# Interleaving the last two column chunks of the output projection with the routing of a hybrid decoder layer

## The chip, the cores and the metric

The kernel runs on one NeuronCore of a Trainium2 chip. The metric is the device time of one execution in microseconds; the median of three runs before the change is 1849.28 us (1847.2 to 1850.42).

## The reference, cut to what matters

One decoder layer for 1024 prompt tokens and 32 sample tokens (1056 in all, width 1024). An mLSTM branch and a windowed attention branch are merged, and then:

```
x = x + mixed @ w_out                       # output projection, 1024 x 1024
hx = rmsnorm(x, norm_ffn)
g_logits = hx @ w_group + b_group           # 4 groups
e_logits = hx @ w_router + b_router         # 32 experts, 8 in each group
grp = argmax(g_logits); top 2 experts in the group; gate = softmax(top2) * p_group
each expert: (silu(xb @ w_gate[e]) * (xb @ w_up[e])) @ w_down[e], on the tokens sent to it
x = x + weighted sum of the two experts; final rmsnorm
```

A token's place in its expert's block of 128 rows is its rank among the tokens that chose this expert, so the routing of all tokens has to be finished before the first expert can gather its rows.

## The kernel before, in words

Five instruction streams are written out by hand and meet at semaphores: PE (TensorE), ACT (ScalarE), DVE (VectorE), POOL (GpSimd) and SP (which issues most DMAs). Each engine works its own stream in program order. Every fp32 product is made of three passes on split operands (`three`, lines 778 to 782): a high and a low part of the activations (aTh, aTl) and of the weights (whi, wlo). ACT writes the high part of a weight chunk (`split_hi`, line 1336), DVE the low part (`split_lo`, line 1749).

The output projection works in four column chunks c = 0 to 3 of 256 columns (CW), and in each chunk over nine token tiles t = 0 to 8 (NT = 9; the last has 32 tokens). One such step is a token group: 24 matmuls, 8 depth tiles by three passes (`token_group`). Groups use two PSUM banks ZB[0] and ZB[1] in turn, and DVE adds each to the residual x2 (line 2256, semaphore o_ev). A tile is complete when its group of chunk 3 is added. From there, for each tile, a chain runs through all the engines:

- ACT squares the row and sums it (line 1641), DVE scales the sum (msq, line 2266), POOL raises it to -1/2 (line 2550), DVE writes the normed row h2 (line 2279), and POOL stores it to h2_scratch (line 2555).
- PE transposes h2 (`normed`, line 787, eight 128x128 transposes), ACT copies the transposes out of PSUM to h2T (line 1336), and PE multiplies them by the router weights (`logits`, line 1186, semaphore n_lg).
- DVE picks the group and the two experts (`top_two`, lines 2208 to 2235, semaphore r_t at its end), a chain of some 15 small dependent instructions.
- PE counts the earlier tokens of each expert (`ranks`, lines 1196 and 1197, semaphore r_r, into the spare columns of a ZB bank), DVE reads the rank out and builds one-hot matrices (`rank`, lines 2241 to 2246, semaphore r_o), and PE turns them into the table of rows (`placed`, line 1203).

In chunk 3, PE's order in step t is: group (3, t), ranks(t-4), normed(t-1), logits(t-2), placed(t-4). Chunks 0 to 2 carry no routing. The loop of chunk 3 runs four steps longer than there are tiles (t = 9 to 12) to bring the last tiles through. DVE's order in step t is: residual of (3, t), rank(t-4), msq(t), top_two(t-3), h2(t), with the low part of the first expert's gate weights at t = 2. ACT's order in step t is: square(t), which waits for the residual of tile t, and then the copy h2T(t-1); at t = 2 and t = 8 the high part of an expert's weights comes between the two.

After the last tile, DVE builds the index tables (`tables`, lines 2284 to 2291), POOL gathers the first expert's rows from h2_scratch (line 2572), and the 32 experts follow, each with 3 MB of weights. SP issues the next weights of the experts (line 709) once all of h2 is written and x2 is stored.

Of the kernel before, what the change touches and what calls it, by code (L numbers as in the profile page):

```python
# [19 lines left out]
ALU = mybir.AluOpType  # L20
# [54 lines left out]
def build(nc, x_prompt, x_sample, state_C, state_n, state_m, cache_k, cache_v, w_in, b_if, norm_mix,  # L75
# [30 lines left out]
    with ctx:  # L106
# [136 lines left out]
        with s4:  # L243
# [5 lines left out]
            with s4a:  # L249
# [9 lines left out]
                wr = b4("wr", [128, KT, NGRP + NE])  # L259
                rb = b4("rb", [128, 36])  # L260
                LG = b4("LG", [128, NT, 8])
                LE = b4("LE", [128, NT, NE])
# [6 lines left out]
                A = b4("A", [128, NT, NE])  # L269
                Ac = b4("Ac", [128, NT + 1, NE])  # L270
# [9 lines left out]
            with s4k:  # L280
                k4 = lambda n, s, dt=F32: alloc(s4k, n, s, dt)
                k4("padk", [128, (TOP - 3584 - KEEP) // 4])
# [10 lines left out]
                scr = k4("scr", [128, NE])  # L293
                sl = k4("sl", [128, 4, 2 * NT])
# [256 lines left out]
        def RB(t):  # L551
            return ZB[t % 2][:, CW:CW + NE]
# [20 lines left out]
        def _(sp):  # L573
# [112 lines left out]
            sp.wait_ge(mx_lo, NG)  # L686
            sp.dma_start(gF[:, :], norm_ffn.to_broadcast([128, D])).then_inc(ld_r, 16)
            with nc.allow_non_contiguous_dma(reason="36 columns"):
                sp.dma_start(wr[:, :, 0:NGRP], w_group[0].rearrange("(k p) n -> p k n", p=128)).then_inc(ld_r, 16)
                sp.dma_start(wr[:, :, NGRP:NGRP + NE], w_router[0].rearrange("(k p) n -> p k n", p=128)).then_inc(ld_r, 16)  # L690
            sp.dma_start(rb[:, 0:NGRP], b_group.to_broadcast([128, NGRP])).then_inc(ld_r, 16)
            sp.dma_start(rb[:, NGRP:NGRP + NE], b_router.to_broadcast([128, NE])).then_inc(ld_r, 16)
# [5 lines left out]
            for t in range(NT):  # L698
                sp.wait_ge(o_ev, 3 * NT + t + 1)
                sp.dma_start(x2_d[tok(t), :], x2[0:rows(t), t, :]).then_inc(st_x, 16)  # L700
# [72 lines left out]
        def _(pe):  # L773
# [406 lines left out]
            def logits(u):  # L1180
# [4 lines left out]
                for k in range(KT):  # L1185
                    mm = pe.matmul(pq[0:rows(u), 0, 0:NGRP + NE], h2T[u % 2][:, k, 0:rows(u)], wr[:, k, :],
                                   start=(k == 0), stop=(k == KT - 1))
                mm.then_inc(n_lg, 1)

            def ranks(u):  # L1190

                pe.wait_ge(r_t, u + 1)
                pe.wait_ge(o_ev, min(3 * NT + u + 4, 4 * NT))
                if u >= 2:
                    pe.wait_ge(r_o, u - 1)
                pe.matmul(RB(u), C("ustrict"), A[:, u, :], start=True, stop=False)
                pe.matmul(RB(u), onesf[:, :], Ac[:, u, :], start=False, stop=True).then_inc(r_r, 1)

            def placed(u):

                pe.wait_ge(r_o, u + 1)
                for k in range(2):
# [5 lines left out]
            for c in range(4):  # L1208
                for t in range(NT + 4 if c == 3 else NT):
                    q = NT * c + t  # L1210
                    if t < NT:
                        if q >= 2:
                            pe.wait_ge(o_ev, q - 1)
                        else:
                            pe.wait_ge(q_ev, 47 + q)
                        if t == 0:
                            pe.wait_ge(w_lo, W(N_WO + c))
                        if c == 0:
                            pe.wait_ge(mx_lo, -(-min(128 * (t + 1), T) // NC))
                        if c == 3 and t >= 5:  # L1220
                            pe.wait_ge(r_o, t - 4)
                        token_group(c % 2, t, ZB[q % 2]).then_inc(o_mm, 1)
                        if t == NT - 1:
                            pe.wait_ge(o_mm, q + 1)
                            pe.sem_inc(w_use, 1)  # L1225
                    if c < 3:
                        continue
                    if t >= 4:
                        ranks(t - 4)
                    if t < NT:  # L1230
                        if t >= 1:
                            normed(t - 1)
                        if t >= 2:
                            logits(t - 2)
                        if t >= 4:
                            placed(t - 4)
                    else:
                        if t <= NT + 1:
                            logits(t - 2)
                        placed(t - 4)  # L1240
                        if t == NT:
                            normed(t - 1)
            pe.wait_ge(n_lc, NT)
            pe.matmul(pq[:, 0, 64:64 + NE], onesf[:, :], Ac[:, NT, :], start=True, stop=True).then_inc(r_p, 1)
# [53 lines left out]
            pe.wait_ge(r_v, R_OVT)  # L1298
# [5 lines left out]
            down(NE - 1, 1, P_OVER - 1)  # L1304
            any_ = pe.value_load(ovt[0:1, 0, 0:1], min_val=0, max_val=1)
# [22 lines left out]
        def _(act):  # L1328
# [304 lines left out]
            for c in range(3):  # L1633
                split_hi(N_WO + c + 1, (c + 1) % 2, (c + 1) % 2, lds(N_WO + c + 1))
            for t in range(NT + 1):
                if t < NT:
                    n = rows(t)
                    act.wait_ge(o_ev, 3 * NT + t + 1)
# [4 lines left out]
                if t == 2:  # L1643
                    split_hi(N_MOE, 0, 0, lds(N_MOE))
                if t == NT - 1:
                    split_hi(N_MOE + 1, 1, 1, lds(N_MOE + 1))
                if t >= 1:
# [8 lines left out]
                    i_.then_inc(n_tc, 1)  # L1656

# [83 lines left out]
        def _(ve):  # L1741
# [446 lines left out]
            ve.memset(LG[:, :, :], -3e38)  # L2188
            ve.memset(LE[:, :, :], 0.0)
            ve.memset(onesf[:, :], 1.0)  # L2190
            ve.memset(Ac[:, 0, :], 0.0)
# [12 lines left out]
            def top_two(t):  # L2204
# [3 lines left out]
                ve.tensor_tensor(LG[0:n, t, 0:NGRP], pq[0:n, 0, 0:NGRP], rb[0:n, 0:NGRP], ALU.add)  # L2208
                ve.tensor_tensor(LE[0:n, t, :], pq[0:n, 0, NGRP:NGRP + NE], rb[0:n, NGRP:NGRP + NE], ALU.add
                                 ).then_inc(n_lc, 1)  # L2210
# [22 lines left out]
                ve.tensor_tensor(A[:, t, :], O[:, 0, t, :], O[:, 1, t, :], ALU.add)  # L2233
                ve.drain()
                ve.tensor_tensor(Ac[:, t + 1, :], Ac[:, t, :], A[:, t, :], ALU.add).then_inc(r_t, 1)

            def rank(t):

                ve.wait_ge(r_r, t + 1)
                for k in range(2):  # L2240
                    ve.tensor_tensor_reduce(out=scr[:, :], in0=RB(t), in1=O[:, k, t, :], scale=1.0, scalar=0.0,
                                            op0=ALU.mult, op1=ALU.add, accum_out=rk[:, k, t:t + 1])
                    ve.tensor_scalar(OB[t % 2][:, k, :], O[:, k, t, :], vt[:, k, t:t + 1], None, ALU.mult)
                    ve.drain()
# [4 lines left out]
            for c in range(4):  # L2249
                for t in range(NT + 4 if c == 3 else NT):  # L2250
                    q, n = NT * c + t, rows(t)
                    if t < NT:
                        ve.wait_ge(*LX2(t))
                        ve.wait_ge(o_mm, q + 1)
                        xc = x2[0:n, t, c * CW:(c + 1) * CW]
                        ve.tensor_tensor(xc, xc, ZB[q % 2][0:n, 0:CW], ALU.add).then_inc(o_ev, 1)
                    if c < 3:
                        if t == 1:
                            n_ = N_WO + c + 1
                            split_lo(n_, n_ % 2, n_ % 2)  # L2260
                        continue
                    if t >= 4:
                        rank(t - 4)
                    if t < NT:
# [436 lines left out]
```

## Time and profile before

| | |
|---|---|
| device time, median of 3 | 1849.28 us |
| device time of the profiled execution | 1847.37 us |
| its span (first to last instruction) | 1845.5 us |
| PE busy | 1695.3 us (92%) |
| DVE busy | 886.5 us (48%) |
| ACT busy | 712.1 us (39%) |
| DMA, mean | 148 GB/s |
| mean granted clock of TensorE | 0.964 of full |

"Busy" counts the time in which an engine has an instruction in work. The granted clock is the share of TensorE's full speed that the chip allows; 1.00 is 2.4 GHz, 0.50 is 1.2 GHz. Times in the rows further down are microseconds from the start of the span. The routing lies between about 1371 and 1466 us.

### The profile page before, as it was taken

Reading aid. Unit: us, or ns where it says so; the run is one execution under the profiler, and the core shown is the slowest. Engines: PE = TensorE matmul, PEld = TensorE weight load, DVE = VectorE, ACT = ScalarE, POOL = GpSimd, SP = SyncE. Lnnn points to the kernel's source line nnn. Section 1 sums busy time; section 2 is a strip of 40 time slices with the busy share of each in tenths; the row PEclk is TensorE's granted clock in tenths of the full one; section 3 lists DMA queues with packets and bytes.
Section 4 is the critical chain, followed back from the end, with each engine's and each line's share of the span. In section 5 each row is a group of like instructions: output and inputs, shape, how many; then the busy total and the mean of one; then the engine's idle time right before and its main releaser. Section 6 shows DMA issues by size and latency. Waiting matters only on the chain.

```text
span 1845.5 us, 31817 instructions
## 1 busy us (share of the span) xinstructions
PE 1695.3 (92%) x12303; PEld 1570.7 (85%) x12304; DVE 886.5 (48%) x1770; ACT 712.1 (39%) x1234; POOL 229.8 (12%) x241
## 2 busy tenths in 40 slices
PE   5999999999999999999999979999998499999980
PEld 3998998999989999888888769999998499999870
DVE  5532223123123110555566632344326689898867
ACT  5423223222232222334444432222112278888762
POOL 3001002001002135100000000000001122333320
PEclk8999999999999999999999989999998599999995
DMA  6033303404215325232222232224213489999987
GB/s 190 24 95 101 118 24 110 131 9 155 78 37 172 126 83 171 76 109 68 69 68 69 87 118 88 88 68 175 84 59 137 153 323 377 369 372 375 363 303 283
DMA packets 141571, 272.46 MB, mean 148 GB/s; under 512 B 36068, under 2 KB 106988, under 8 KB 129132
## 3 DMA queue, kind: packets, MB, share of 16 engines
q1 hardware_dynamic: 105088, 210.70, 32.9%
q0 software_dynamic: 16880, 40.27, 6.2%
q10 hardware_dynamic: 19488, 19.87, 3.2%
q8 instruction: 83, 1.36, 0.3%
q14 instruction: 32, 0.26, 0.0%
HBM read 223.16 MB, written 65.51 MB: 156 GB/s over the span
## 4 chain that ended last, share of the span: by engine, by line
PE 75%; DMA 11%; DVE 7%; issue 3%; ACT 3%; DVEq 1%; SPq 0%; POOL 0%; ACTq 0%; POOLq 0%
PE pb L780 19%; PE pb L781 18%; PE pb L782 18%; DMA stage<-in_w_gate_e 8%; DVE wlo L1749 2%; PE pq L1118 2%; PE pw L1094 2%; PE pq L854 2%; PE pw L871 2%; DMA stage<-ys_scratch 1%; PE pw L780 1%; PE pb L1104 1%; PE pw L782 1%; PE pw L781 1%; ACT whi L1336 1%
## 5 line engine op out<-in xcount | busy, mean ns | idle before, releaser
L780 PE MATMUL pb<-aTh,wlo 128*128 128x352 f32 x1152 | 384.9, 334 | 18.1 <-DVE aTl L2148 8.3
L780 PE MATMUL pb<-whi,aTl 128*128 128x256 f32 (+1 forms) x1296 | 376.0, 290 | 3.9 <-PE pb L782 2.7
L782 PE MATMUL pb<-aTh,whi 128*128 128x352 f32 x1152 | 371.1, 322 | 0.0
L781 PE MATMUL pb<-aTl,whi 128*128 128x352 f32 x1152 | 371.0, 322 | 0.0
L781 PE MATMUL pb<-wlo,aTh 128*128 128x256 f32 (+1 forms) x1296 | 366.8, 283 | 0.0
L782 PE MATMUL pb<-whi,aTh 128*128 128x256 f32 (+1 forms) x1296 | 364.4, 281 | 0.0
L780 PEld LDWEIGHTS pb<-aTh,wlo 128*128 128x128 f32 x1152 | 217.3, 189 | 48.2 <-issue 34.1
L780 PEld LDWEIGHTS pb<-whi,aTl 128*128 128x128 f32 (+1 forms) x1296 | 233.8, 180 | 17.0 <-issue 8.3
L1749 DVE TENSOR_TENSOR wlo<-stage,whi 128x2048 fp32r<-128x2048 f32 x74 | 169.2, 2287 | 148.0 <-ACT whi L1336 147.7
L782 PEld LDWEIGHTS pb<-whi,aTh 128*128 128x128 f32 (+1 forms) x1296 | 235.0, 181 | 0.9
L781 PEld LDWEIGHTS pb<-wlo,aTh 128*128 128x128 f32 (+1 forms) x1296 | 233.5, 180 | 2.0
L781 PEld LDWEIGHTS pb<-aTl,whi 128*128 128x128 f32 x1152 | 217.9, 189 | 0.0
L782 PEld LDWEIGHTS pb<-aTh,whi 128*128 128x128 f32 x1152 | 217.5, 189 | 0.0
L1336 ACT ACTIVATE whi<-stage 128x2048 fp32r<-128x2048 f32 x74 | 141.4, 1911 | 66.2 <-PEq L1225 46.2
L1749 DVE TENSOR_TENSOR aTl<-stg,aTh 128x2048 fp32r<-128x2048 f32 x64 | 146.2, 2284 | 14.9 <-ACT aTh L1336 14.9
L1336 ACT ACTIVATE aTh<-stg 128x2048 fp32r<-128x2048 f32 x64 | 121.9, 1919 | 14.3 <-DMA stg<-in_w_up_e 9.6
L1564 ACT ACTIVATE Sm<-Sm,nmx 128x257 f32<-128x257 f32 x128 | 64.3, 504 | 122.3 <-DVE nmx L2075 122.3
L780 PE MATMUL pw<-whi,xl 128*128 128x256 f32 x256 | 74.2, 290 | 2.5 <-DVE xl L2393 2.5
L780 PE MATMUL pw<-aTh,xl 128*128 128x256 f32 x256 | 73.1, 286 | 0.3 <-DVE aTl L1749 0.3
L782 PE MATMUL pw<-whi,xh 128*128 128x256 f32 x256 | 72.7, 284 | 0.0
L781 PE MATMUL pw<-wlo,xh 128*128 128x256 f32 x256 | 72.6, 284 | 0.0
L782 PE MATMUL pw<-aTh,xh 128*128 128x256 f32 x256 | 71.7, 280 | 0.0
(391 smaller groups left out, 2686.7 us busy)
## 6 DMA issues: line engine op xcount, KB each, us to landing
stg<-in_w_down_e SPq DMA_DIRECT2D x32, 1024.0 KB, 14.3
stage<-in_w_in SPq DMA_DIRECT2D x30, 1024.0 KB, 5.3
stage<-in_w_gate_e SPq DMA_DIRECT2D x16, 1024.0 KB, 14.7
stage<-in_w_up_e SPq DMA_DIRECT2D x16, 1024.0 KB, 14.7
stg<-in_w_gate_e SPq DMA_DIRECT2D x16, 1024.0 KB, 15.0
stg<-in_w_up_e SPq DMA_DIRECT2D x16, 1024.0 KB, 15.0
zg_scratch<-go ACTq DMA_DIRECT2D x48, 176.0 KB, 1.8
sgt<-zg_scratch SPq DMA_DIRECT2D x16, 528.0 KB, 3.6
```

Source lines behind the costliest of these rows:

```text
L780: pe.matmul(out, ll, rh, start=first, stop=False)
L781: pe.matmul(out, lh, rl, start=False, stop=False)
L782: return pe.matmul(out, lh, rh, start=False, stop=last)
L854: mm = pe.matmul(qc, qT[:, d, tok(c)], Ce[:, d, :], start=(d == 0), stop=(d == 1))
L871: mm = pe.matmul(pw[:, d, 0:MD + 1], kw[c % 2][:, d * 128:(d + 1) * 128], v1[:, c, :], start=True, stop=True)
L1094: mm = pe.matmul(pw[:, e, 0:256], qTs[lo:lo + AD, u, :], kd[lo:lo + AD, u // 4, :, :].rearrange("p s t -> p (s t)"), start=True, stop=True)
L1104: mm = pe.transpose(AB[u % 2][:, (2 * e + half) * 128:(2 * e + half + 1) * 128], Sm[u % 2][:, e, half * 128:(half + 1) * 128], ident)
L1118: mm = pe.matmul(pq[lo:lo + AD, gp, j * 128:(j + 1) * 128], vv[:, gp * 128 + lo:gp * 128 + lo + AD], PTs[u % 2][:, 2 * e + half, :], start ...
L1336: return act.activation(out, in_, ACT.Copy, scale=scale)
L1564: i_ = act.activation(Sm[u % 2][:, e, :], Sm[u % 2][:, e, :], ACT.Exp, bias=nmx[:, h:h + 1], accum_out=den[:, h:h + 1])
L1749: ve.tensor_tensor(WL[sl], stg[st][:, :], WH[sl].bitcast(F32), ALU.subtract).then_inc(w_lo, 1)
```

## The change

Chunks 0 and 1 stay as they are. Chunks 2 and 3 are no longer worked one after the other but in pairs: PE makes (2,0), and then for t = 0 to 8 the groups (2, t+1) and (3, t) with the routing work of earlier tiles between and behind them. PE's order in step t is now: group (2, t+1), placed(t-3), normed(t-1), group (3, t), ranks(t-2), logits(t-1). Behind the last tile stand placed(6), normed(8), logits(8), ranks(7), placed(7), ranks(8), placed(8).

DVE's order in step t is now: residual of (3, t), rank(t-2), msq(t), h2(t), top_two(t-1), residual of (2, t+2); at the end rank(7), top_two(8), rank(8). ACT's order in step t is: square(t), two small copies `valued`(t-2), the copy h2T(t-1). `valued` is the product that DVE made in `rank` (line 2243), moved to ACT; it waits for the end of top_two of its tile (r_t). The high parts of the first expert's gate and up weights move on ACT from t = 2 and t = 8 to the step t = 9 (between valued(7) and the copy h2T(8)) and behind valued(8); their low parts move on DVE behind the tables and behind the first x_low.

Further edits: one add instead of two takes the logits out of PSUM (LL holds LG and LE side by side, and the router product is 40 columns wide instead of 36); the two choices of a token are counted side by side (64 columns) instead of through their sum A, which goes; rank reads out with two wider instructions; two memsets of LG and LE shrink to the last tile; the loads of the router weights wait for a small memset; PE waits for the overflow flag behind the experts instead of ahead of them.

```diff
+            def mixed(c, t):
+                q = GO(c, t)
+                if q >= 2:
+                    pe.wait_ge(o_ev, q - 1)
...
+                if q % 2 == 1 and c >= 2 and t >= 4:
+                    pe.wait_ge(r_o, t - 3 if c == 2 else NT - 3)
+                token_group(c % 2, t, ZB[q % 2]).then_inc(o_mm, 1)
...
+            mixed(2, 0)
+            for t in range(NT):
+                if t + 1 < NT:
+                    mixed(2, t + 1)
+                if t >= 3:
+                    placed(t - 3)
+                if t >= 1:
+                    normed(t - 1)
+                mixed(3, t)
+                if t >= 2:
+                    ranks(t - 2)
+                if t >= 1:
+                    logits(t - 1)
+            placed(NT - 3)
+            normed(NT - 1)
+            logits(NT - 1)
+            for t in range(NT - 2, NT):
+                ranks(t)
+                placed(t)
...
+            def valued(u):
+                act.wait_ge(r_t, u + 1)
+                if u >= 2:
+                    act.wait_ge(r_r, u)
+                for k in range(2):
+                    i_ = copy(OB[u % 2][:, k, :], O[:, k, u, :], scale=vt[:, k, u:u + 1])
+                i_.then_inc(r_a, 1)
             for t in range(NT + 1):
                 if t < NT:
-                    act.wait_ge(o_ev, 3 * NT + t + 1)
+                    act.wait_ge(o_ev, GO(3, t) + 1)
...
-                if t == 2:
+                if t >= 2:
+                    valued(t - 2)
+                if t == NT:
                     split_hi(N_MOE, 0, 0, lds(N_MOE))
-                if t == NT - 1:
-                    split_hi(N_MOE + 1, 1, 1, lds(N_MOE + 1))
                 if t >= 1:
                     u = t - 1
                     act.wait_ge(n_tr, u + 1)
...
+            valued(NT - 1)
+            split_hi(N_MOE + 1, 1, 1, lds(N_MOE + 1))
...
-            ve.memset(LG[:, :, :], -3e38)
-            ve.memset(LE[:, :, :], 0.0)
+            ve.memset(wr[:, :, NGRP:8], 0.0)
+            ve.memset(rb[:, NGRP:8], -3e38).then_inc(init_v, 1)
...
+            for t in range(NT):
+                residual(3, t)
+                if t >= 2:
+                    rank(t - 2)
...
+                if t >= 1:
+                    top_two(t - 1)
+                if t + 2 < NT:
+                    residual(2, t + 2)
+            rank(NT - 2)
+            top_two(NT - 1)
+            rank(NT - 1)
```

## Rows read from the trace of the kernel before

**Rows 1.** The page: its first line
```profile
span 1845.5 us, 31817 instructions
```

**Rows 2.** Windows: length, busy (count) of PE, PEld, DVE, ACT, POOL, clock, DMA, GB/s
```profile
1345.50:1371.60 26.10, 25.81 (x216) 25.41 (x216) 5.98 (x11) 1.84 (x1) 0.00 (x0) 1.00 0.13 42
1371.60:1431.20 59.60, 52.20 (x400) 50.41 (x400) 34.34 (x138) 17.80 (x31) 8.18 (x15) 0.91 0.33 133
1500.00:1780.00 280.00, 274.17 (x1984) 256.49 (x1983) 251.85 (x230) 231.97 (x227) 90.91 (x55) 1.00 0.98 368
```

**Rows 3.** Chain that ended last, warm step t = 5: start us, us, what
```profile
1403.93 0.44 PE pq L1203 x4
1404.37 0.20 PE pb L780
...
1407.18 0.13 PE pb L782
```

**Rows 4.** Timeline, all engines, same step: start us, us, engine line op, [idle before]
```profile
1407.41 0.42 DVE L2256 TENSOR_TENSOR x<-x,pb 128x256 f32<-128x256 f32 x1 [1.00 <-PE pb L782]
1407.50 1.07 PE L787 MATMUL pb<-cst,h 128*128 128x128 f32 x8
1407.86 1.06 ACT L1641 ACTIVATE junk<-x 128x1024 f32<-128x1024 f32 x1 [5.41 <-DVE x L2256]
1408.92 1.07 ACT L1336 ACTIVATE h2T<-pb 128x512 f32<-128x512 f32 x2
1409.12 0.15 DVE L2208 TENSOR_TENSOR LG<-pq,rb 128x4 f32<-128x4 f32 x1
1409.51 1.95 PE L1186 MATMUL pq<-wr,h2T 128*128 128x36 f32 x16 [0.94 <-DVE LE L2209]
1412.83 0.19 DVE L2235 TENSOR_TENSOR Ac<-Ac,A 128x32 f32<-128x32 f32 x1
```

**Rows 5.** Timeline, first tile of chunk 3, from residual to transposes
```profile
1374.85 0.42 DVE L2256 TENSOR_TENSOR x<-x,pb 128x256 f32<-128x256 f32 x1 [2.99 <-PE pb L782]
1378.74 1.09 PE L787 MATMUL pb<-cst,h 128*128 128x128 f32 x8 [1.15 <-DVE h L2279]
```

**Rows 6.** Timeline, start of the tail
```profile
1431.34 0.41 DVE L2256 TENSOR_TENSOR x<-x,pb 32x256 f32<-32x256 f32 x1 [0.82 <-PE pb L782]
1431.97 1.07 PE L787 MATMUL pw<-cst,h 128*128 128x128 f32 x8
1432.84 1.89 ACT L1336 ACTIVATE whi<-stage 128x2048 fp32r<-128x2048 f32 x1
1434.63 1.05 ACT L1336 ACTIVATE h2T<-pw 128x512 f32<-128x512 f32 x2
1439.20 2.18 DVE L2243 TENSOR_SCALAR OB<-O,vt 128x32 f32<-128x32 f32 x1
1439.48 1.86 POOL L2591 MEMSET xg<- 128x1024 f32 x2
```

**Rows 7.** Timeline, end of the tail
```profile
1459.45 0.19 DVE L2235 TENSOR_TENSOR Ac<-Ac,A 128x32 f32<-128x32 f32 x1
1461.93 0.48 DVE L2246 TENSOR_SCALAR OR<-cst,rk 128x128 f32<-128x128 f32 x2 [0.31 <-issue]
1463.57 0.25 DVE L2284 TENSOR_SCALAR emp<-pq,big 128x32 f32<-128x32 f32 x1 [1.16 <-PE pq L1203]
1465.02 0.23 ACT L1702 ACTIVATE ge<-ge 128x36 f32<-128x36 f32 x1 [10.15 <-DVEq L2303]
1465.62 2.75 POOL L2572 DMA_INDIRECT xg<-h_scratch,idx  x1 [24.27 <-DVEq L2303]
```

**Rows 8.** Windows again: clock in chunk 3, and the DMA queues in the tail
```profile
1392.00:1398.50 6.50, 6.50 (x32) 6.50 (x32) 3.49 (x14) 0.21 (x1) 0.61 (x2) 0.50 0.23 93
1412.50:1415.75 3.25, 3.25 (x17) 3.25 (x17) 1.61 (x3) 0.00 (x0) 0.00 (x0) 0.50 0.02 5
1451.00:1465.00 14.00, 6.23 (x32) 5.48 (x29) 8.16 (x50) 3.86 (x3) 0.00 (x0) 0.50 0.01 2
```

More of the change, by code:

```diff
@@ L549, in build, with GO @@
         R_IDX, R_WGT, R_OVT, R_OVER = 1, 2, 3, 4
-        def RB(t):
-            return ZB[t % 2][:, CW:CW + NE]
+        RB = ZB[1][:, CW:CW + 2 * NE]
+        PAIRS = [(2, 0)] + [(c, t + 3 - c) for t in range(NT - 1) for c in (2, 3)] + [(3, NT - 1)]
+        def GO(c, t):
+            return NT * c + t if c < 2 else 2 * NT + PAIRS.index((c, t))
         def PG(e):
@@ L1206, in placed @@
                     mm.then_inc(r_p, 1)
[L1208 to L1222, printed above, removed]
-                        if t == NT - 1:
[L1224 to L1242, printed above, removed]
@@ new lines, in _ @@
+            for c in range(2):
+                for t in range(NT):
+                    mixed(c, t)
+            mixed(2, 0)
[11 more added lines that the diff above has]
+                    logits(t - 1)
@@ new lines, in residual @@
+            def residual(c, t):
+                q, n = GO(c, t), rows(t)
+                ve.wait_ge(*LX2(t))
+                ve.wait_ge(o_mm, q + 1)
+                xc = x2[0:n, t, c * CW:(c + 1) * CW]
+                ve.tensor_tensor(xc, xc, ZB[q % 2][0:n, 0:CW], ALU.add).then_inc(o_ev, 1)
+            for c in range(2):
+                for t in range(NT):
+                    residual(c, t)
+                    if t == 1:
+                        n_ = N_WO + c + 1
+                        split_lo(n_, n_ % 2, n_ % 2)
@@ new lines, in _ @@
+            split_lo(N_WO + 3, (N_WO + 3) % 2, (N_WO + 3) % 2)
+            residual(2, 0)
+            residual(2, 1)
+            for t in range(NT):
+                n = rows(t)
+                residual(3, t)
+                if t >= 2:
+                    rank(t - 2)
+                ve.wait_ge(n_sq, t + 1)
+                ve.tensor_scalar(msq[0:n, t:t + 1], ssum[0:n, t:t + 1], 1.0 / D, EPS, ALU.mult, ALU.add
+                                 ).then_inc(n_ms, 1)
+                if t == 0:
+                    ve.wait_ge(ld_r, 80)
+                ve.wait_ge(n_rs, t + 1)
+                if t >= 2:
+                    ve.wait_ge(n_tr, t - 1)
+                    ve.wait_ge(st_h[t % 2], 16 * (t // 2))
+                ve.scalar_tensor_tensor(out=h2[t % 2][0:n, :], in0=x2[0:n, t, :], scalar=rstd[0:n, t:t + 1],
+                                        in1=gF[0:n, :], op0=ALU.mult, op1=ALU.mult).then_inc(n_h, 1)
+                if t >= 1:
+                    top_two(t - 1)
+                if t + 2 < NT:
+                    residual(2, t + 2)
@@ L2300, in _ @@
             dv, xv_, pg, nm = (r1[:, k, :] for k in range(2, 6))
+            tot, ov, incl = (cnt[:, k, :] for k in range(3))
+            ve.wait_ge(r_p, 2)
+            ve.tensor_copy(sc2[:, 0, :, :], pq[:, 0, 64:64 + 2 * NE].rearrange("p (k e) -> p k e", k=2))
             ve.tensor_tensor(ge[:, :, :], LG[:, :, 0:NGRP], m8[:, :, 0:1].to_broadcast([128, NT, NGRP]), ALU.subtract)
@@ L2304, in _ @@
             ve.nop().then_inc(r_v, 1)
-            split_lo(N_MOE + 1, 1, 1)
-            ve.wait_ge(r_p, 2)
-            tot, ov, incl = (cnt[:, k, :] for k in range(3))
-            ve.tensor_copy(tot, pq[:, 0, 64:64 + NE])
+            split_lo(N_MOE, 0, 0)
+            ve.tensor_tensor(tot, sc2[:, 0, 0, :], sc2[:, 0, 1, :], ALU.add)
             ve.drain()
```

107 lines of the change are left out of this document (43 added, 64 removed).

## The prediction

> **What bounds the kernel now.** I read the page first [rows 1], then windows over the stages [rows 2], then the chain that ended last inside chunk 3 [rows 3], and last the timeline of all engines over one tile [rows 4] and over the two ends of the routing [rows 5 to 7].
>
> The windows show three kinds of time. Chunk 2 is 26.1 us of plain matmuls for nine token groups, with PE at 25.8 us busy and the clock at 1.00 [rows 2]: 26.1 / 9 = 2.90 us for a group. Chunk 3 has the same nine groups and takes 59.6 us [rows 2]; the 33.5 us more are routing work and waits. The tail, from the end of the last group, 0.10 us ahead of its residual at 1431.34 [rows 6], to the first gather at 1465.62 [rows 7], is 34.4 us in which the last tiles pass through the chain one by one. The experts behind it keep the DMA queues at 0.98 and PE at 274 of 280 us [rows 2]; the change leaves their loop alone, so they start earlier or later and last as long.
>
> A warm step of chunk 3 is 7.5 us from group to group: group 2.94 us (1404.37 to 1407.31 [rows 3]), ranks 0.2 us (1407.31 to 1407.50), eight transposes and a wait until 1409.51, logits 1.95 us [rows 4], placed 0.44 us [rows 3]. top_two holds DVE from 1409.12 to 1413.02, 3.9 us [rows 4]. The reader should note one order in [rows 4]: the copy h2T starts at 1408.92, directly behind the square of the tile whose residual has just been added (1407.86 plus 1.06). ACT works its stream in order, so this copy can't start before the current group is done. Before, nobody waits for it: logits(t-2) read a copy made one step earlier.
>
> **Step one: the new order puts that copy on PE's path.** After, step t ends with group (3, t), ranks(t-2), logits(t-1). logits(t-1) needs the copy h2T(t-1), which stands on ACT behind square(t), which waits for the residual of group (3, t), the one just finished. So in every step PE stands still from the end of ranks until this chain is through. From the end E of group (3, t): residual starts at +0.10 and the square at +0.55 (1407.86 against 1407.31 [rows 3, 4]), the copy could follow at +1.61, the two small copies of `valued` come first, then 1.07 us of copy [rows 4] and about 0.1 us of semaphore. The two small copies are not in the trace; the nearest row is an ACT operation of 36 columns, 0.23 us [rows 7], so together they cost 0.2 us (overlapped) to 0.5 us, and I take 0.4. Logits starts at E + 3.2 us; ranks fills 0.3 of it, and 2.9 us are lost. What is queued behind it is all of PE: the next pair of groups, and with them every later tile.
>
> The Trainium skill has a price for `valued`: "ScalarE: Activation LUTs", section What ACT_TABLE_LOAD costs, gives 186 ns and 0.833 ns for each element, and 93 ns more for a scale read from a pointer, with 93 ns of overlap between two. An estimate by that page is 0.43 us for the pair; no row of before shows such an operation.
>
> A full step is then 3.2 + logits 1.95 + group 2.90 + placed 0.44 + transposes 1.07 + group 2.90 = 12.5 us at full clock. DVE has room: counted from E it has rank at +0.9 to +2.1, msq, POOL, h2 done at +4.2, waits for logits at +5.2, top_two without the second add and the sum A (3.6 us) to +8.8, residual to +9.2. DVE is late for nothing; PE and the copy make the period.
>
> **Step two: the schedule at full clock.** Chunk 2 still starts at 1345.5 [rows 2]. Four groups, (2,0), (2,1), (3,0), (2,2), end at 1357.1; the low weights of chunk 3 (2.3 us of DVE) now lie beside (2,0) and (2,1). The first h2 is ready 3.9 us after its residual (1374.85 to 1378.74 [rows 5]), here 1358.2; transposes and (3,1) bring E1 = 1362.2. logits(0) has no `valued` ahead: 2.8 + 1.95, then 2.90 + 1.07 + 2.90, E2 = 1373.8. Five periods of 12.5 give E7 = 1436.3, and the last step has only one group: 3.2 + 1.95 + 0.44 + 1.07 + 2.90 = 9.6, E8 = 1445.9. Before, E8 is 1431.24. The pairs cost +14.6 us.
>
> **Step three: the clock.** In chunk 3 before, the granted clock is 0.50 for 6.5 us and for 3.25 us [rows 8]; both begin behind a gap in which PE has had transposes, waits and the narrow router and one-hot products between two groups. Such a stretch costs half its length, 3.3 and 1.6 us. Before has five such gaps (behind the groups of tiles 3 to 7; the warm one above runs from 1407.31 to the next group, 4.6 us), and two lost the clock. After, seven gaps (behind (3,1) to (3,7)) last 4.8 to 5.1 us, and they are emptier: 2.9 us of standing still and the 36-column product, while the transposes lie elsewhere. I take five of seven at 2.0 to 2.4 us, less where the slow stretch falls beside the waiting: +10 us. The bounds are 0 (none) and 7 x 3.3 = 23 us.
>
> **Step four: the tail.** From E8: ranks(6) and rank(6) on DVE until +2.2, msq, POOL, h2(8) at +4.3; ACT's square, `valued`(6) and copy give logits(7) at +3.2 to +5.2. top_two(7) runs from +5.3. It meets POOL's memsets of xg, which stand behind the last h2 store; beside them a DVE operation of about 0.24 us took 2.18 us before [rows 6], so I add 1.4 us: +10.3. Now ACT: `valued`(7), the high part of the expert's gate weights 1.89 us, and only then the copy h2T(8), +13.1. (That a finished transpose waits behind such a split is seen before: transposes end at 1433.04, the copy starts at 1434.63 with the end of whi [rows 6].) logits(8) +14.3, ranks(7) +15.4, rank(7) +16.6, top_two(8) +20.2, ranks(8) +21.4, rank(8) +22.6, placed(8) +23.7. From top_two to placed before is 1459.64 to 1463.5, 3.9 us [rows 7], against 3.5 here. From there to the gather 2.1 us (1463.5 to 1465.62 [rows 7]): +25.8, and 0.7 for logits(7) at the low clock: 26.5. Before it is 34.4: -7.9 us. The DMAs that SP issues behind the last h2 move with it; the queues stand idle for 14 us ahead of the gather (share 0.01 [rows 8]), so the 4 MB still fit.
>
> **Edits at nothing.** The split of the first expert's gate weights falls into DVE's wait for the gathered rows (before, the up weights lay there); the up weights come behind x_low, where DVE otherwise waits for PE's first product; if that cover went, 2.3 us. One add instead of two and the sum A are counted in 3.6. The smaller memsets bring -0.2 us ahead of the first residual. Forty instead of 36 router columns: logits is timed by its weight loads, 0 to +0.1 us a tile, inside the rounding.
>
> **Sum.** +14.6 + 10 - 7.9 - 0.2 = +16.5 us. The profiled execution took 1847.37 us for a span of 1845.5 [rows 1]; after, about 1863.9. The median of the runs shown is 1.9 us above that execution: 1849.3 + 16.5 = 1865.8; I say 1866.
>
> **The rivals.**
> A, the pairs cover the routing: if logits found its copy ready, a period would be 9.6 us, E8 = 1445.9 - 7 x 2.9 = 1425.6, and with the shorter tail the sum is -5.6 - 7.9 - 0.2 = -14, some 1835. For it: PE and DVE both have the room. Against it: the order on ACT [rows 4]. It decides at one point, whether the copy h2T(t-1) is done before group (3, t) ends. 0.09.
> B, the stall is there, but the clock holds: +14.6 - 7.9 - 0.2 = +6.5, 1856. For it: three of five gaps before kept the clock. 0.24.
> C, the clock falls in every gap and stays low over two groups: +14.6 + 23 - 7.9 - 0.2 = +29.5, 1879. 0.09. The Trainium skill, "TensorE: Matmul & The Clock Gate", section HAM oscillation — how this bites in real kernels, says that a loop in which TensorE idles long enough between bursts is throttled anew in each iteration. By that rule C would be the time; the trace shows it for two gaps of five [rows 8].
> D, the tail doesn't shrink, since the last two tiles still pass the chain in turn with ACT's split between them: +14.6 + 10 - 0.2 = +24, 1874. Against it: before, four tiles stood in that queue, now two. 0.05.
>
> **How the numbers follow.** The forecast has 0.53, with its own range 1859 to 1873. About 0.2%, 3.7 us, is what a measurement of this kernel can tell. Faster is A: 0.09. Within 0.2% is the low edge of B, with a shorter tail than I worked out: 0.04. Slower: 0.87. The range 1852 to 1875 leaves out A and most of C.
>
> **What would show it.** In the profile after: PE idle of 2.5 to 3 us ahead of the logits in each step, released by ACT's h2T copy; groups in pairs with a period of 12 to 15 us; chunks 2 and 3 together about 110 us against 85.7; from the last group to the first gather 25 to 28 us; the granted clock at 0.50 in several places of the pairs; the experts' window unchanged in length. The prediction is wrong if logits isn't released by the copy, if the period is under 10 us, or if the experts' stage changes by more than 2 us.

## The result and the profile after

The kernel after takes 1866.59 us (median of four, 1864.89 to 1868.91), the kernel before 1848.24 us on the same chip (1846.68 to 1850.42). The ratio is 1.0099, 95% interval 1.0086 to 1.0112: slower by 18.3 us. The prediction said 1866, within 1852 to 1875. Two executions of later kernels, one of each, took over 3400 us and are left out of every median and range below.

The profiled execution of after took 1864.89 us. First the page's first line, then three windows (columns as in [rows 2]): both last column chunks, the tail up to the first gather, and a stretch of the experts.

```profile
span 1863.2 us, 31802 instructions
...
1346.40:1459.05 112.65, 91.77 (x656) 88.56 (x656) 43.49 (x169) 20.36 (x43) 8.17 (x15) 0.86 0.20 80
1459.05:1483.74 24.69, 12.14 (x66) 11.05 (x66) 10.95 (x58) 10.50 (x16) 3.44 (x5) 0.55 0.53 202
1518.00:1798.00 280.00, 275.98 (x1990) 257.95 (x1989) 252.78 (x230) 233.06 (x228) 88.94 (x55) 1.00 0.98 369
```

The span is 17.7 us longer than before [rows 1]. Chunk 2 starts at 1346.4, 0.9 us later than in before (1345.5 [rows 2]). The two chunks take 112.65 us against 85.7 [rows 2]: +26.9. The tail takes 24.7 us against 34.4 [rows 6, 7]: -9.7. The experts' window is as full as before (PE 275.98 against 274.17 us, DMA share 0.98 in both [rows 2]). So the first gather is 18.1 us later (1483.74 against 1465.62 [rows 7]). From there to the end of the span it is 379.5 us against 379.9: nothing behind the gather wins or loses.

What a step looks like now stands in the timeline of after, all engines, step t = 5 (columns as in [rows 4]); it answers to [rows 4].

```profile
1418.76 0.39 PE L1202 MATMUL pb<-Ac,onesf 128*128 128x64 f32 x2
1418.86 0.42 DVE L2277 TENSOR_TENSOR x<-x,pb 128x256 f32<-128x256 f32 x1 [3.70 <-PE pb L786]
1419.32 1.06 ACT L1663 ACTIVATE junk<-x 128x1024 f32<-128x1024 f32 x1 [11.15 <-DVE x L2277]
1420.38 0.52 ACT L1349 ACTIVATE OB<-O,vt 128x32 f32<-128x32 f32 x2
1420.80 1.05 ACT L1349 ACTIVATE h2T<-pb 128x512 f32<-128x512 f32 x2
1421.91 1.98 PE L1190 MATMUL pq<-wr,h2T 128*128 128x40 f32 x16 [2.76 <-ACT h2T L1349]
1423.72 0.43 PE L784 MATMUL pb<-whi,aTl 128*128 128x256 f32 x1
...
1427.34 0.28 PE L786 MATMUL pb<-whi,aTh 128*128 128x256 f32 x1
```

The reader is to see the staircase: residual, square, the two small copies of `valued`, the copy h2T, logits. PE stands still for 2.76 us in the middle of it, and the row names who ends the wait. ACT itself had been idle for 11.15 us before the square: the copy isn't late because ACT is loaded but because of its place in ACT's order. The last two rows show the clock: the same 256-column product takes 0.43 us right behind the logits and 0.28 us from 1427.34 on.

The same wait, summed over the routing (view of the waits of after; who waited for whom, us in total, times, longest):

```profile
PE pq L1190 <- ACT h2T L1349: 22.7, 8, 4.3
```

### The profile page after: what moved, and what is told of

It is laid out like the page before. It is cut to its first block, busy times and chain, and to the rows that moved or that the text cites. A ratio compares the mean times of both kernels' runs of the same rounds, so it can differ in the third digit from the quotient of the medians.

```text
span 1863.2 us, 31802 instructions
## 1 busy us (share of the span) xinstructions
PE 1707.0 (92%) x12303; PEld 1580.6 (85%) x12304; DVE 881.0 (47%) x1737; ACT 715.9 (38%) x1252; POOL 227.4 (12%) x241
## 4 chain that ended last, share of the span: by engine, by line
PE 76%; DMA 10%; DVE 6%; ACT 3%; issue 3%; DVEq 1%; SPq 0%; POOL 0%; ACTq 0%; POOLq 0%
PE pb L784 19%; PE pb L785 18%; PE pb L786 18%; DMA stage<-in_w_gate_e 7%; DVE wlo L1773 2%; PE pq L1122 2%; PE pw L1098 2%; PE pq L858 1%; PE pw L875 1%; PE pw L784 1%; PE pw L786 1%; PE pw L785 1%; DMA stage<-ys_scratch 1%; PE pq L1190 1%; PE pb L1108 1%
## 5 line engine op out<-in xcount | busy, mean ns | idle before, releaser
L784 PE MATMUL pb<-whi,aTl 128*128 128x256 f32 (+1 forms) x1296 | 380.3, 293 | 3.3 <-PE pb L786 2.4
## 6 DMA issues: line engine op xcount, KB each, us to landing
stage<-in_w_gate_e SPq DMA_DIRECT2D x16, 1024.0 KB, 14.6
```

The source lines that it names most:

```text
L784: pe.matmul(out, ll, rh, start=first, stop=False)
```

## The experiments

There are two suspects, the copy's place in ACT's order and the pairing of the chunks, and beside them the clock, the `valued` copies and the memsets. Each was taken away alone.

**The copy ahead of the square.** In ACT's loop the block that copies h2T(t-1) moves from the end of step t to its beginning; all else is as after.

```diff
             for t in range(NT + 1):
+                if t >= 1: <wait for the transposes, copy h2T(t-1)>
                 if t < NT: <square of tile t>
                 if t >= 2: valued(t - 2)
                 if t == NT: split_hi(N_MOE, 0, 0, lds(N_MOE))
-                if t >= 1: <wait for the transposes, copy h2T(t-1)>
```

> The changed kernel with one edit on ACT: in each step the copy h2T(t-1) comes ahead of square(t) instead of behind square(t) and valued(t-2). The copy is then free as soon as the transposes are done and runs beside the group (3, t). My theory (PE stands still for the copy in every step): the period falls from 13.7 us to about 9.6 us, the last group ends near 1426 instead of 1459 us, the gaps in which the clock fell shrink from 5 to 2.3 us, and in the tail logits(8) no longer waits for the split of the gate weights; 1830 us, at most 1840. Rival one (DVE's chain of small operations sets the period, the copy is only the last waiter): the period stays above 12.5 us and the time at 1858 to 1868 us. Rival two (only the low clock costs, and PE keeps it with or without the wait): the wait ahead of logits goes, and the period falls by less than 2 us, 1852 us or more.

Measured: 1828.82 us (1825.98 to 1831.26), ratio to before 0.9895 (0.988 to 0.991). The timeline of this kernel, around one logits, and its window over the warm pairs:

```profile
1404.96 1.09 ACT L1349 ACTIVATE h2T<-pw 128x512 f32<-128x512 f32 x2 [4.29 <-PE pw L791]
1407.63 0.33 PE L1201 MATMUL pb<-O,cst 128*128 128x64 f32 x2
1408.02 1.93 PE L1190 MATMUL pq<-wr,h2T 128*128 128x40 f32 x16
1408.35 1.06 ACT L1673 ACTIVATE junk<-x 128x1024 f32<-128x1024 f32 x1 [2.30 <-DVE x L2277]
...
1372.00:1425.10 53.10, 51.64 (x445) 50.64 (x444) 31.14 (x137) 15.32 (x36) 6.50 (x12) 1.00 0.30 120
```

The copy is made at 1404.96, over 2 us before the group ends, and logits carries no wait. PE is busy for 51.64 of 53.10 us at a clock of 1.00; the squares stand 9.24 us apart (1399.11 to 1408.35) where after has 13.70. One move on ACT is worth 37.8 us, twice the loss: in the profiles 33.1 us of it lie in the two chunks (79.55 us instead of 112.65) and 5.1 in the tail (19.6 instead of 24.7). The changed kernel without the wait beats before by 20 us.

**`valued` back on DVE.** The two small copies go from ACT to the place in DVE's `rank` where they stood before.

```diff
-                if t >= 2: valued(t - 2)                       # ACT
+                    ve.tensor_scalar(OB[t % 2][:, k, :], O[:, k, t, :],
+                                     vt[:, k, t:t + 1], None, ALU.mult)   # DVE, in rank(t)
```

> The changed kernel with the two small copies valued(t-2) taken off ACT and made by DVE in rank, as before the change. They stand ahead of the copy h2T with 0.42 us (1379.28 to 1379.70 in the trace of after). My theory: every us ahead of the copy is a us of PE, so seven steps with 0.42 us each and the tail give 3 to 4 us back, 1863 us; DVE has the room. Rival (DVE sets the period): it gets slower, by 7 x 0.3 us, or doesn't change.

Measured: 1859.84 us (1858.35 to 1866.04), ratio 1.0058 (1.0045 to 1.0072), so 6.8 us less than after, where 3 to 4 were expected. The timeline of this kernel, one logits, and then ACT in the tail:

```profile
1423.37 1.98 PE L1190 MATMUL pq<-wr,h2T 128*128 128x40 f32 x16 [2.35 <-ACT h2T L1348]
...
1463.49 1.89 ACT L1348 ACTIVATE whi<-stage 128x2048 fp32r<-128x2048 f32 x1
...
1469.14 0.45 ACT L1348 ACTIVATE h2T<-pb 128x128 f32<-128x128 f32 x2 [3.76 <-PE pb L791]
```

The wait shrinks from 2.76 to 2.35 us and the period from 13.70 to 13.28 (squares at 1407.91 and 1421.19): 0.42 each, some 2.9 us in seven. That is the expected part. The rest is in the tail: `valued`(7) waits for top_two(7), and on ACT both the split `whi` and the copy h2T(8) stand behind it. With `valued` gone, the split runs at 1463.49, beside the slow logits(7), and h2T(8) waits only for its transposes; the tail takes 21.1 us instead of 24.7, 3.6 less. The profiled execution is the slowest of the five (1866.04 us): its clock was at 0.50 for 37.5 us of the two chunks, against 30.7 in after, and that hides the gain in its total.

**PE kept busy in the gap.** 20 products of 256 columns, whose results nobody reads, stand ahead of logits in steps 2 to 8.

```diff
                 if t >= 1:
+                    if 2 <= t < NT:
+                        for _ in range(20):
+                            pe.matmul(TB[t % 2][0][:, 0:256], aTh[:, 0, 0:128],
+                                      aTh[:, 0, 0:256], start=True, stop=True)
                     logits(t - 1)
```

> The changed kernel with the wait left as it is, but 20 idle matmuls of 256 columns (into a PSUM bank that the next transposes overwrite; nothing reads them) ahead of logits(t-1) in steps 2 to 8. They fill about 2.3 of the 2.9 us in which PE stands. My theory (the wait costs 2.9 us a step and the low clock another 1.7): the clock stays at 1.00 in the pairs, the period falls from 13.7 to about 12.1 us, and the time to 1855 us. Rival (the low clock is only seen beside the wait and costs nothing, because the slow group runs while others work): no change within 2 us. Second rival (the clock fell because of the narrow router products, not the wait): the clock still falls behind logits, and it is no faster.

Measured: 1857.03 us (1856.25 to 1857.5), ratio 1.0044 (1.0029 to 1.006). Timeline of one step of this kernel, and its window:

```profile
1414.45 2.64 PE L1249 MATMUL pw<-aTh 128*128 128x256 f32 x20
1414.82 1.06 ACT L1667 ACTIVATE junk<-x 128x1024 f32<-128x1024 f32 x1 [9.66 <-DVE x L2281]
1416.30 1.06 ACT L1353 ACTIVATE h2T<-pb 128x512 f32<-128x512 f32 x2
1417.41 1.98 PE L1190 MATMUL pq<-wr,h2T 128*128 128x40 f32 x16 [0.32 <-ACT h2T L1353]
...
1427.02 1.06 ACT L1667 ACTIVATE junk<-x 128x1024 f32<-128x1024 f32 x1 [9.66 <-DVE x L2281]
...
1373.00:1444.60 71.60, 69.39 (x586) 67.78 (x586) 30.92 (x132) 15.24 (x36) 6.50 (x12) 1.00 0.22 89
```

Useless work makes the kernel 9.6 us faster. The products lie inside the wait (logits still starts when the copy is done), and the granted clock stays at 1.00 for 71.6 us. The period of 12.20 us (1414.82 to 1427.02) is the step at full clock with the wait in it. What remains to the first experiment is 28 us. In the profiles 24.0 of it lie in the two chunks (103.55 us against 79.55): the standing still itself, and some 5 us for two stretches in which the clock still fell, behind the first gap, which has no filler, and ahead of the last group. The other 3.9 us are the tail.

**The tail alone.** Only in ACT's last step the copy h2T(8) goes ahead of `valued`(7) and the split.

```diff
-                if t >= 2: valued(t - 2)
-                if t == NT: split_hi(N_MOE, 0, 0, lds(N_MOE))
+                if 2 <= t < NT: valued(t - 2)
                 if t >= 1: <copy h2T(t-1)>
+            valued(NT - 2)
+            split_hi(N_MOE, 0, 0, lds(N_MOE))
```

> The changed kernel with one edit in ACT's last step alone: the copy h2T(8) comes ahead of valued(7) and of the high part of the gate weights. Everything up to the last group stays. My theory of the tail: logits(8) and ranks(7) are held by the copy behind the 1.9 us split (the copy starts at 1471.42 in after, the split at 1469.62, top_two(7) ended at 1469.1); with the copy done early, ranks(7) follows top_two(7) directly and the first gather comes 2.5 to 4 us earlier: 1863 us. Rival (the tail is set by DVE's top_two, rank, top_two in a row): no change within 1 us.

Measured: 1861.7 us (1859.28 to 1864.14), ratio 1.0071 (1.0057 to 1.0085): 4.9 us less than after, where 1863 and 2.5 to 4 us at the gather were expected. Timeline of after, then of this kernel:

```profile
1469.18 0.53 ACT L1349 ACTIVATE OB<-O,vt 128x32 f32<-128x32 f32 x2 [7.08 <-DVE Ac L2257]
1469.62 1.89 ACT L1349 ACTIVATE whi<-stage 128x2048 fp32r<-128x2048 f32 x1
1471.42 0.42 ACT L1349 ACTIVATE h2T<-pb 128x128 f32<-128x128 f32 x2
1471.89 1.28 PE L1190 MATMUL pq<-wr,h2T 128*32 128x40 f32 x16 [4.27 <-ACT h2T L1349]
```

```profile
1466.65 0.45 ACT L1349 ACTIVATE h2T<-pb 128x128 f32<-128x128 f32 x2 [5.55 <-PE pb L791]
1467.15 1.28 PE L1190 MATMUL pq<-wr,h2T 128*32 128x40 f32 x16 [0.54 <-ACT h2T L1349]
```

In after, ACT waits 7.08 us for top_two(7) and then runs the split, with h2T(8) behind both, and PE waits 4.27 us. Here PE waits 0.54 us, and from the last group to the gather it takes 21.0 us instead of 24.7: 3.7 less. The last 1.2 us of the medians' difference are within their spread.

**Logits one group later.** logits(t-1) goes from behind group (3, t) to behind group (2, t+2), so that the copy has a group's time.

```diff
                 if t + 1 < NT: mixed(2, t + 1)
+                if t >= 2: logits(t - 2)
                 if t >= 3: placed(t - 3)
 ...
-                if t >= 1: logits(t - 1)      # behind group (3, t) and ranks
```

> The changed kernel with ACT as in after (the copy behind the square and valued), but PE's logits(t-1) one group later, behind group (2, t+2). The copy then runs beside that group. My theory (PE stood for the copy alone): the wait ahead of logits goes and the period falls to 9.3 to 9.7 us as in the run with the copy ahead (9.24 us there), so the pairs end near 1426 to 1430 us; the tail stays as in after (24 us), since ACT's order is not touched: 1833 to 1838 us. Rival (it was ACT's order in itself that helped, by feeding DVE earlier): top_two now starts 3 us later in the step and DVE sets the period, over 11 us, 1850 us or more.

Measured: 1845.12 us (1841.02 to 1849.13), ratio 0.9975 (0.9964 to 0.9986): 7 to 12 us more than expected. The timeline of this kernel, one step:

```profile
1412.80 1.06 ACT L1664 ACTIVATE junk<-x 128x1024 f32<-128x1024 f32 x1 [8.10 <-DVE x L2278]
1413.76 0.28 PE L784 MATMUL pb<-whi,aTl 128*32 128x256 f32 x1 [1.13 <-DVE OR L2269]
1414.28 1.06 ACT L1350 ACTIVATE h2T<-pw 128x512 f32<-128x512 f32 x2
1416.95 1.95 PE L1190 MATMUL pq<-wr,h2T 128*128 128x40 f32 x16 [0.30 <-PE pb L786]
1423.67 1.06 ACT L1664 ACTIVATE junk<-x 128x1024 f32<-128x1024 f32 x1 [8.33 <-DVE x L2278]
```

The wait for the copy is gone in the pairs, and with it 21 us; but the period is 10.5 to 10.9 us (10.87 from 1412.80 to 1423.67), not the 9.24 of the first experiment. Group (2, t+1) now directly follows the rank products, which write a part of the same PSUM buffer that the group needs, and so it waits 1.13 us for DVE to have read them, in five steps: logits had covered that. No run takes this wait away alone, and the last 0.2 to 0.5 us of the period are not traced. The tail, with after's order on ACT, is 24.7 us, against 19.6 in the first experiment. The move of the copy is the better cure: it leaves PE's order as it is.

**The pairing undone, copy first.** Chunk 2 runs alone again, then chunk 3. With it go what the order needs: the rank products use the spare columns of both ZB banks in turn instead of ZB[1] alone, the semaphore counts that PE waits for are changed, and DVE's low part of chunk 3's weights comes at its old place. The rest is as in the first experiment.

```diff
-        PAIRS = [(2, 0)] + [(c, t + 3 - c) for t in range(NT - 1) for c in (2, 3)] + [(3, NT - 1)]
+        PAIRS = [(c, t) for c in (2, 3) for t in range(NT)]
 ...
-            for c in range(2):
+            for c in range(3):
                 for t in range(NT):
                     mixed(c, t)
-            mixed(2, 0)
 ...
-                if t + 1 < NT: mixed(2, t + 1)
```

> Pairing undone, everything else of the run e1_copy_first kept: chunk 2 runs through all tiles first, then chunk 3 with the same routing order around it, DVE without the second residual in a step. My theory (with the copy free, the pairs give each tile's chain the matmuls of a second group to hide behind): without them the chain residual, square, msq, POOL, h2, transposes, group sets a period of about 8.2 us for one group, the last group ends near 1440 us instead of 1425, and the time is 1843 us, up to 1850 if the clock falls in the gaps of 5 us between groups; 15 us or more above e1_copy_first. Rival (the pairing is worth nothing, e1's gain over before comes from the lighter DVE work and the shorter tail): the same 1829 us.

Measured: 1848.48 us (1845.16 to 1850.65), ratio 0.9996 (0.9986 to 1.0006). Without pairing and without the wait the kernel is as fast as before. That equality hides a trade. From the last group to the gather it takes 19.3 us, against 34.4 in before [rows 6, 7]; but the two chunks take 99.85 us, against 85.7 [rows 2]. Besides the edits that are small in themselves (one add instead of two, `valued` on ACT, the splits in other places), the change also brought the routing closer behind the groups: logits one step behind instead of two, ranks two instead of four. Fewer tiles are left for the tail, and each has less time in the chunk. No run changes this distance alone, so what it costs and brings is argued and not shown.

The windows over the two chunks, of the first experiment and of this kernel, and then this kernel's waits:

```profile
1345.60:1425.15 79.55, 76.89 (x656) 75.68 (x656) 42.31 (x169) 22.28 (x45) 8.17 (x15) 1.00 0.29 114
...
1346.10:1445.95 99.85, 86.28 (x656) 84.00 (x656) 42.95 (x169) 22.30 (x45) 8.17 (x15) 0.91 0.23 91
```

```profile
PE pb L791 <- DVE h L2296: 7.9, 5, 4.0
...
PE pw L791 <- DVE h L2296: 5.3, 4, 2.2
```

PE, in its transposes, waits 13.2 us for h2 in all (3.0 in the first experiment): with one group for a step, the chain through DVE and POOL is longer than PE's work. That is one part of what pairing covers. The other is the clock: here it is at 0.50 in five stretches of 3.4 us, which cost some 8.5 us, and in the first experiment it does not fall in the chunks at all. The two come to 18.7 of the 20.3 us between the windows. Against before, too, the paired kernel wins less in the chunks (79.55 against 85.7, and some 5 of these 6 us are the clock that before lost [rows 8]) than in the tail (19.6 against 34.4).

**The pairing undone, ACT in after's order.**

```diff
 the kernel of the experiment before this one, and in ACT's loop:
-                if t >= 1: <copy h2T(t-1)>          # first in the step
                 if t < NT: <square of tile t>
                 ...
+                if t >= 1: <copy h2T(t-1)>          # last in the step
```

> Pairing undone and ACT in after's order: the same unpaired kernel with the copy h2T behind square and valued. My theory (in after the wait for the copy is the same for each tile with or without pairs, so the pairing hides nothing): period 3.2 + 1.95 + 0.44 + 1.07 + 2.9 = 9.6 us at full clock and about 11.3 with the clock falling in each gap, last group near 1459 us as in after, 1866 us within 6. Rival (the pairing itself is what made it slow, by moving chunk 2's matmuls into the stretch where the clock falls): clearly faster than after, 1850 us or less.

Measured: 1879.3 us (median of three, 1878.28 to 1887.24), ratio 1.0162 (1.0141 to 1.0182): 7 us above the upper end that I expected. The profiled execution is the slowest of the three, 1887.24 us. Its window over one period, and in it the logits and the transposes:

```profile
1412.50:1426.20 13.70, 11.04 (x56) 10.90 (x56) 5.17 (x23) 2.44 (x7) 0.99 (x3) 0.63 0.18 74
...
1413.38 3.64 PE L1190 MATMUL pq<-wr,h2T 128*128 128x40 f32 x16 [2.76 <-ACT h2T L1346]
...
1417.67 1.95 PE L791 MATMUL pw<-cst,h 128*128 128x128 f32 x8
```

The period is 13.70 us, as in after, though a step has one group less. With one group between two gaps the clock is at 0.50 for 10 of the 13.7 us: logits takes 3.64 us instead of 1.98, the transposes 1.95 instead of 1.07. I had put the clock's share at what it is in after. Over the two chunks the clock is at 0.50 for 65 us of this execution and for 31 us of after's; half of the difference, 17 us, is what its chunks are longer (129.8 against 112.65 us). So my theory that pairing hides nothing here was wrong by the clock.

**Is that the clock?** The same kernel with the 20 products of the third experiment in the gap.

```diff
                 if t >= 1:
+                    if 2 <= t < NT:
+                        for _ in range(20): <a product of 256 columns>
                     logits(t - 1)
```

> The unpaired kernel in after's order on ACT (e7_unpaired_after_order, 1883 us) with the 20 idle matmuls ahead of logits(t-1) in steps 2 to 8 (nothing reads them). There the period is 13.7 us, 10 of them at the low clock. My theory (at full clock the wait costs a tile the same with pairs and without, so all that the pairing gave between e7 and after is the clock): the period falls to 9.6 to 10 us, the clock stays high, and the time comes to 1857 us within 4, as in the paired kernel with the same filler (1857.0 us). Rival (the pairing hides work of the tile's chain even with the wait in place): the unpaired one stays 8 us or more above 1857.

Measured: 1860.81 us (1857.74 to 1863.24), ratio 1.0061 (1.0041 to 1.0082). Its window over the warm steps:

```profile
1398.00:1452.00 54.00, 52.09 (x441) 50.88 (x439) 28.89 (x127) 15.24 (x36) 6.50 (x12) 1.00 0.29 118
```

In the warm steps the clock is at 1.00 and the period falls from 13.70 to 9.33 us. It is the clock: 18.5 us of the kernel's time by the medians. The time is 3.8 us above the paired kernel with the same filler, just inside the 4 us of the theory.

**The memsets of xg out of DVE's way.** The first experiment's kernel, in which each of POOL's two memsets waits for a top_two to be done.

```diff
-            for x in xg:
+            for k, x in enumerate(xg):
+                gp.wait_ge(r_t, NT - 1 + k)
                 gp.memset(x[:, :], 0.0)
```

> The run e1_copy_first with one edit on POOL: its two memsets of xg wait for the ends of top_two(7) and top_two(8), when DVE stands for PE, instead of running beside top_two(7). In e1_copy_first a DVE operation of 0.23 us took 1.70 us beside them (1430.34). My theory (the memsets hold a DVE operation that starts beside them, and that lies on the tail's path): the tail, from the last group to the first gather, falls from 19.6 to about 18 us, and the time by 1 to 1.5 us, 1827.5 us. Rival (the long DVE operation was held by something else, such as its instruction's own start): the long operation stays, the tail too.

Measured: 1826.2 us (1822.58 to 1828.33), ratio 0.9877 (0.9858 to 0.9895). Timeline of the first experiment, then of this kernel:

```profile
1430.16 1.86 POOL L2623 MEMSET xg<- 128x1024 f32 x2
1430.34 1.70 DVE L2242 TENSOR_SCALAR gmk<-cst,r 128x4 f32<-128x4 f32 x1
...
1442.71 0.25 DVE L2314 TENSOR_SCALAR emp<-pq,big 128x32 f32<-128x32 f32 x1 [1.16 <-PE pq L1209]
1444.76 2.88 POOL L2604 DMA_INDIRECT xg<-h_scratch,idx  x1 [12.74 <-DVEq L2336]
...
1450.98 1.97 PE L1262 MATMUL pb<-cst,xg 128*128 128x128 f32 x8 [7.83 <-DMA xg<-h_scratch,idx]
```

```profile
1432.62 0.23 DVE L2242 TENSOR_SCALAR gmk<-cst,r 128x4 f32<-128x4 f32 x1
...
1434.97 0.95 POOL L2624 MEMSET xg<- 128x1024 f32 x1 [2.52 <-DVE Ac L2257]
...
1443.50 0.25 DVE L2314 TENSOR_SCALAR emp<-pq,big 128x32 f32<-128x32 f32 x1 [1.16 <-PE pq L1209]
1447.63 1.13 POOL L2604 DMA_INDIRECT xg<-h_scratch,idx  x1 [6.42 <-issue]
...
1451.91 1.97 PE L1262 MATMUL pb<-cst,xg 128*128 128x128 f32 x8 [7.97 <-DMA xg<-h_scratch,idx]
```

The DVE operation takes 0.23 us again instead of 1.70, and from the last residual (1425.24 and 1427.52) to the row `emp` it is 16.0 us against 17.5. The row of the gather starts 4.1 us behind `emp` instead of 2.05, so that the tail as I measured it, up to that start, is 20.2 us and not shorter. But the row is shorter too, 1.13 us instead of 2.88, and what PE waits for is the data: its first product on gathered rows starts 8.4 us behind `emp` in this kernel and 8.3 us in the first experiment. From the last residual to that product it is 24.4 us against 25.7. So of the 1.5 us that DVE won 1.4 arrive at PE, within the 1 to 1.5 us of the theory; the start of the gather's row was the wrong place to measure the tail. Why the row starts later stays open ("issue"). The medians differ by 2.6 us, which is as small as the spread of these runs and doesn't measure the gain.

## Why the prediction was right, and where its terms were off

The six kernels that cross the two causes, medians in us (before, measured beside them: 1847.9 to 1849.0):

```
                        copy first in ACT's step   copy last (as after)   last, PE kept busy
chunks 2 and 3 paired           1828.8                  1866.6                1857.0
chunk 2 on its own              1848.5                  1879.3                1860.8
```

Read along a row: the place of the copy costs 37.8 us paired and 30.8 us unpaired. Down a column: pairing gives 19.7, 12.7 and 3.8 us. In the middle column that is the clock, and in the first some 8.5 us of it are; in the last it is small, since there the standing still remains and the clock hardly falls. The change contains a good part and a bad one, and the bad one is twice as large.

**Step one, the copy on PE's path: right.** Forecast: logits at E + 3.2 us. The group's last product starts at 1418.48, the residual at 1418.86, so E = 1418.77 and logits at 1421.91 is E + 3.14. The wait is 2.76 us in a warm step, forecast 2.9. For the pair of `valued` I took 0.4 us; it holds the copy from 1420.38 to 1420.80, 0.42 us, and taking it away shortened the period by as much. The estimate by the Trainium skill, "ScalarE: Activation LUTs", section What ACT_TABLE_LOAD costs, was 0.43 us, and the trace agrees for the time in which the pair holds the copy; its row lasts 0.52 us.

**Rival A, the pairs cover the routing: ruled out for this kernel, and right in what decides it.** It was to hold if the copy is done before the group ends. Where the first experiment makes that so, the period is 9.24 us (the rival said 9.6) and the time 1829 (it said 1835). The 6 us between the times lie in the tail: the rival took my 26.5 us, and with the copy first it is 19.6.

**Step two, the schedule: 2 to 3 us too long.** At full clock the period is 12.20 us with the filler, forecast 12.5; that is 1.5 us of it. From the start of chunk 2 to the end of the last group I had 100.4 us at full clock; it was 112.65 us. At half clock are some 31 us of the pairs (2 stretches of 6.8 and 5 of 3.4), which cost half of that, about 15.4: 97.3 us without it. The filler's own figure is 103.55 us with two slow stretches left (6.8 and 3.4 us, 5.1 of cost): 98.4.

**Step three, the clock: the mis-sized term.** I took five of seven gaps and +10 us; it was all seven and +15.4. One slow stretch in a window of after, and the last one:

```profile
1396.60:1400.10 3.50, 3.50 (x19) 3.50 (x19) 2.48 (x14) 0.00 (x0) 0.00 (x0) 0.52 0.00 0
...
1451.10:1458.00 6.90, 6.90 (x35) 6.17 (x35) 2.54 (x14) 0.00 (x0) 0.00 (x0) 0.51 0.07 25
```

I had leant on before, where three gaps of five kept the clock [rows 8] (my windows there were a little short: the two stretches last 6.8 and 3.4 us), though I had written that the new gaps are emptier. Rival B (the clock holds, 1856) is therefore out; what it describes is the third experiment's 1857. Rival C (every gap, over two groups, 1879) had the count right and the length wrong: five stretches of seven end after 3.4 us.

The Trainium skill, "TensorE: Matmul & The Clock Gate", section HAM oscillation — how this bites in real kernels, says that a loop in which TensorE idles long enough between bursts is throttled anew in each iteration. The trace agrees in all seven gaps, in each of which PE stands still for about 2.8 us, and the 9.6 us that idle products bring bear it out. In the unpaired kernel, where less work stands between two gaps, 10 of 13.7 us were slow.

**Step four, the tail: 24.7 us, forecast 26.5.** ACT's order in it came as told: `valued`(7), the split 1.89 us, and only then h2T(8). The 1.4 us for the memset was wrong: POOL's memset ran at 1464.06 to 1465.92, and in that time DVE was waiting for logits(7), which at the low clock took 3.64 us (to 1465.84). Rival D (no shorter tail) is out. One thing in it I had not seen: `valued`(7) doesn't merely take its 0.4 us, it waits for top_two(7) and holds the split and the copy; that is 3.6 us (second experiment) or 3.7 (fourth). At 24.7 us the tail also lies just under the 25 to 28 us that I had named as a sign. Logits(7) at the low clock cost 1.7 us and not the 0.7 that I added.

**The sum.** At the gather: +0.9 (chunk 2 starts later, which I did not have) + 26.9 - 9.7 = +18.1 us, against a forecast of +24.4 (14.6 + 10, -0.2) - 7.9 = +16.5. The clock cost 5.4 us more than I took; the schedule gave 3 us back and the tail 1.8. That the total comes so close is in part luck: these errors nearly cancel.

## What to carry to other kernels

Before work is reordered so that an engine's next step uses a result of the step just ended, look at who makes the result and what stands ahead of it in that engine's order: here ACT was idle for 11 us and yet late, because a copy of 1 us stood behind a square that waited for the newest group. Moving that one block turned a kernel 1% slower into one 1% faster, so a loss of this kind says nothing against the idea it came with; cross the two parts before dropping either. And the stall of TensorE cost more than its length: 2.8 us of standing still before each narrow product also cost 1.5 us a step at half clock.

## What the runs showed of the hardware that I had not expected

- Two kernels have the same wait ahead of logits, 2.76 us. With two groups between two such gaps, the clock was at 0.50 for 3.4 of 13.7 us; with one group, for 10 of 13.7. So the step with less work was exactly as long, 13.70 us in both.
- TensorE work that nobody needs paid for itself: 20 products of 256 columns, 2.64 us of PE, in a wait of 2.76 us gave 9.6 us back in the paired kernel and 18.5 us in the unpaired one.
- A DVE operation on 4 columns took 1.70 us beside POOL's memset and 0.23 us without it; before, one of 32 columns had taken 2.18 us there [rows 6]. Both ended within 0.04 us of the end of the second memset (1432.04 and 1432.02; 1441.38 and 1441.34), though the one in before had started 0.28 us ahead of the first.
- With the memsets moved, the row of the software gather started 4.1 us behind `emp` instead of 2.05 and lasted 1.13 us instead of 2.88, and PE had the rows at the same distance, 8.4 against 8.3 us. No run here says why. The start of such a row is a poor end mark for a stage.
